# Delta-rule mixing stage: its decay totals get their own semaphore, and the norm vectors' wait moves to their readers

## The chip, the cores and the metric

One core of one Trainium2 chip runs the whole program as one launch. The metric is the device time of one execution in microseconds, the median of several runs. For the kernel before it is 3908.13 us (three runs, 3903.12 to 3909.04 us). About 0.2% of that, 7.8 us, is what a measurement of this kernel can tell from no change.

## What is computed

Two transformer-like blocks run one after the other on 1024 latent tokens (with 256 context tokens in the first). The change touches one part of the first block: a delta rule (RWKV-7) with 8 heads of width 64, scanned forwards and backwards over the 1280 tokens.

```python
def _rwkv7_scan(r, w, k, v, a, b, s0, reverse, emit):
    def step(s, inp):
        r_t, w_t, k_t, v_t, a_t, b_t = inp
        sa = jnp.einsum('bhvk,bhk->bhv', s, a_t)
        s = s * w_t[:, :, None, :] + sa[..., None] * b_t[:, :, None, :] + v_t[..., None] * k_t[:, :, None, :]
        y = jnp.einsum('bhvk,bhk->bhv', s, r_t) if emit else None
        return s, y
...
    mu = jnp.mean(y, axis=-1, keepdims=True)
    var = jnp.mean(jnp.square(y - mu), axis=-1, keepdims=True)
    yn = ((y - mu) * lax.rsqrt(var + RW_GN_EPS)).reshape(bsz, l, RW_WIDTH) * lnx_g + lnx_b
```

The kernel does not step through tokens. It works on chunks of 64 tokens, so the decay `w` of a whole chunk enters as one number per channel, the chunk's decay total. `lnx_g` and `lnx_b` are the scale and offset of the norm over the summed output of both directions.

## The kernel before, in words

The program is a row of stages, each with its own buffers and semaphores. At the end of a stage all engines meet at a barrier and GpSimd clears the stage's semaphores (`Stage.clear`, L116 to L120), so nothing of a stage starts before the last one has ended. The order of the stages is: modulation, the first projection, `rwkv_mix` (L972, tiles named `rwmix_...`), `hgrn_mix`, the output projection and the experts, then the second block.

`rwkv_mix` splits the 512 channels into four groups of 128 (two heads each). A group is a chain: it takes ten tiles of 128 tokens one after the other, because each tile's state `S` feeds the next. Inside a tile, the forward and the backward direction and the two 64-token chunks are worked together. A tile is a list of named steps (`slots`, L1018): "turn" (PE transposes the loaded keys and values), "lay" (ScalarE copies the turned values), "prod" and "masked" (products of keys and queries), "t0" and five levels "w", "t" (an inverse by doubling), then "as", "vn", "st" twice (the state update, once per chunk). `interleaved` (L1064) writes the four chains into every engine's instruction stream: chain u runs six steps behind chain u-1, and the streams are strictly in that order on every engine. Tiles of the second half also carry the norm steps, among them "res" (ScalarE, L1333, which reads `lnx`) and "gate" (GpSimd).

All loads stand in one queue, that of SP (L1124 to L1167). For tile 0 it issues `load(0, u)` for the four chains, ten DMAs each (L1132, L1136, L1137), then two DMAs of the decay totals `tot` (L1155, all four chains and all chunks at once, in rows of 20 floats), then `lnx_g` and `lnx_b` (L1156, L1157). These last four count up one semaphore, `once`. Then follow `load(1, u)`, and later loads, which wait until PE has finished with the buffer two tiles back. Each chain's loads count up the chain's own semaphore `loaded`, on which PE alone waits, in "turn" (L1182).

ScalarE, VectorE and GpSimd each wait for all four of the `once` DMAs before their first step (L1286, L1343, L1426). `tot` is first read by GpSimd in "as" (L1463, `faded`) and by VectorE in "st" (L1395), which waits for GpSimd's `faded`. `lnx` is read by ScalarE alone, in "res".

Of the kernel before, what the change touches and what calls it, by code (L numbers as in the profile page):

```python
# [14 lines left out]
P = 128  # L15
# [956 lines left out]
def rwkv_mix(nc, consts, rw, par, mix):  # L972

    GROUPS = QT
# [5 lines left out]
    with Stage(nc, "rwmix") as st:  # L980
# [16 lines left out]
        tot = st.sb("tot", [P, GROUPS, 2, 2 * TILES])  # L997
        lnx, eps = st.sb("lnx", [P, 2, QT]), st.sb("eps", [P, 1])
        ps = [st.psum(f"ps{u}", [P, 2, BANK]) for u in range(GROUPS)]
        once = st.sem("once")  # L1000
        loaded = [[st.sem(f"loaded{u}{z}") for z in range(2)] for u in range(GROUPS)]
        bg_loaded = [[st.sem(f"bg_loaded{u}{z}") for z in range(2)] for u in range(GROUPS)]
        stored = [st.sem(f"stored{u}") for u in range(GROUPS)]
# [120 lines left out]
        @block.sync  # L1124
        def _(sp):
            def load(n, u):
                z, rows = n % 2, slice(u * P, (u + 1) * P)
                PE.wait(sp, products[u], n - 2, "st1")
                for d in range(2):
                    a = tile_of(n, d)  # L1130
                    tk = slice(a * P, (a + 1) * P)
                    sp.dma_start(src[u][:, z, :, d, :], rw["abrk"][d, 0:3, rows, tk].rearrange("j p t -> p j t"))\  # L1132
                        .then_inc(loaded[u][z], 16)
                    for c in range(2):
                        tk = slice(a * P + c * HEAD, a * P + (c + 1) * HEAD)
                        sp.dma_start(kv[u][:, z, K, d, half(1 - c)], rw["k"][d, rows, tk]).then_inc(loaded[u][z], 16)  # L1136
                        sp.dma_start(kv[u][:, z, V, d, half(1 - c)], rw["v"][rows, tk]).then_inc(loaded[u][z], 16)  # L1137

            def load_gates(n, u):

                if second(n - 2):
                    PO.wait(sp, by_pool[u], n - 1, "gate")
                for d in range(2):
                    sp.dma_start(bg[u][:, n % 2, :, d * P:(d + 1) * P], rw["bg"][:, u * P:(u + 1) * P, latent_columns(n, d)]
                                 .rearrange("j p t -> p j t")).then_inc(bg_loaded[u][n % 2], 16)

            def store(n, u):
                PO.wait(sp, by_pool[u], n + 1, "gate")
                for d in range(2):
                    sp.dma_start(mix[u * P:(u + 1) * P, latent_columns(n, d)], res[u][:, d * P:(d + 1) * P]).then_inc(stored[u], 16)  # L1150

            for u in range(GROUPS):
                load(0, u)
            for d in range(2):
                sp.dma_start(tot[:, :, d, :], rw["tot"][d].rearrange("(u p) c -> p u c", p=P)).then_inc(once, 16)  # L1155
            sp.dma_start(lnx[:, 0, :], column(par["lnx_g"])).then_inc(once, 16)  # L1156
            sp.dma_start(lnx[:, 1, :], column(par["lnx_b"])).then_inc(once, 16)  # L1157
            for n in range(1, TILES + 3):
                for u in range(GROUPS):
                    if second(n - 3):  # L1160
                        store(n - 3, u)
                    if n < TILES:
                        load(n, u)
                    if second(n - 1) and n - 1 < TILES:
                        load_gates(n - 1, u)
            for u in range(GROUPS):
                sp.wait_ge(stored[u], 32 * (LAT_TILES // 2))  # L1167
# [115 lines left out]

        @block.scalar
        def _(act):
            act.wait_ge(once, 64)  # L1286

            def body(n, p, u, b):
                def to_inverse(at):
                    PE.wait(act, products[u], n, p)  # L1290
                    return nc.scalar.copy(T[u][:].rearrange("p (e h) t -> p h e t", h=2),
                                          both_banks(b, at, 1).rearrange("p h (e t) -> p h e t", e=2))

                if p == "turn":
                    PE.wait(act, products[u], n, p)
                    for side in range(2):
                        op = nc.scalar.copy(stacked_rows(bk[u], side, side), turned_rows(b, 0, 0, side))
                    op.then_inc(by_scalar[u], 1)
                elif p == "lay":
                    for side in range(2):  # L1300
                        op = nc.scalar.copy(stacked_rows(uv[u], side, 1 - side), turned_rows(b, 0, 2 * P, side))
                    op.then_inc(by_scalar[u], 1)
                elif p == "t0":
                    PE.wait(act, products[u], n, p)
                    nc.scalar.copy(T[u][:].rearrange("p k t -> p (k t)"), b[:, 0, span(TT_AT, 2 * P)]).then_inc(by_scalar[u], 1)
                elif p[0] == "w" and int(p[1]) > 1:
                    PE.wait(act, products[u], n, p)
                    nc.scalar.copy(TT[u][:].rearrange("p e c t -> p (e c t)"), b[:, 0, span(TT_AT, 2 * P)]).then_inc(by_scalar[u], 1)
                elif p[0] == "t":
                    if p == "t1":  # L1310
                        PE.wait(act, products[u], n, p)
                        for c in range(2):
                            nc.scalar.copy(zed[u][half(c)].rearrange("p s h t -> p (s h t)"), b[half(c), 1 - c, span(2 * P, 2 * P)])
                    to_inverse(T_AT).then_inc(by_scalar[u], 1)
                elif p[:2] == "vn":
                    s = int(p[2])
                    PE.wait(act, products[u], n, p)
                    for d in range(2):
                        rows = half(chunk_of(s, d))
                        op = nc.scalar.copy(uv[u][rows, d, s, :], b[rows, 0, span(NEW_AT, P)])  # L1320
                    op.then_inc(by_scalar[u], 1)
                elif p == "square":
                    DV.wait(act, by_vector[u], n, "mean")
                    nc.scalar.activation(sq[u][:], y2[u][:], ACT.Square).then_inc(by_scalar[u], 1)
                elif p == "root":
                    DV.wait(act, by_vector[u], n, "var")
                    nc.scalar.activation(stat[u][:, 2, :], stat[u][:, 1, :], ACT.Sqrt, bias=eps[:, 0:1], scale=1.0 / HEAD)\
                        .then_inc(by_scalar[u], 1)
                elif p == "res":
                    PE.wait(act, products[u], n, "t3" if n < TILES else "back")  # L1330
                    if second(n - 2):
                        act.wait_ge(stored[u], 32 * (n - 1 - CTX_TILES - LAT_TILES // 2))
                    nc.scalar.activation(res[u][:, :], b[:, 0, span(TT_AT, 2 * P)], ACT.Identity, bias=lnx[:, 1, u:u + 1],  # L1333
                                         scale=lnx[:, 0, u:u + 1]).then_inc(by_scalar[u], 1)

            interleaved(body)

        @block.vector
        def _(dve):
            nc.vector.memset(eps[:, :], RW_GN_EPS)  # L1340
            for u in range(GROUPS):
                nc.vector.memset(S[u][:, 0, 0], 0.0)
            dve.wait_ge(once, 64)  # L1343

            def body(n, p, u, b):
                z = n % 2

# [75 lines left out]

        @block.gpsimd
        def _(pool):
            pool.wait_ge(once, 64)  # L1426

            def body(n, p, u, b):
                z = n % 2

# [20 lines left out]
                elif p in ("w1", "w2"):  # L1451
                    PE.wait(pool, products[u], n, p)
                    level(int(p[1]) + 3)
                elif p[:2] == "as":
                    s = int(p[2])
                    if s == 0:
                        DV.wait(pool, by_vector[u], n - 1, "st1")
                    else:
                        DV.wait(pool, by_vector[u], n, "st0")
                    if s == 0 or n < LAST:  # L1460
                        for d in range(2):
                            a = 2 * tile_of(n, d) + chunk_of(s, d)
                            op = nc.gpsimd.tensor_tensor(faded[u][:, s, d, :], S[u][:, z, s, d, :],  # L1463
                                                         tot[:, u, d, a:a + 1].broadcast_to([P, HEAD]), ALU.mult)
                        op.then_inc(by_pool[u], 1)
                elif p == "gate":
                    AC.wait(pool, by_scalar[u], n, "res")
                    y = n - 1
                    pool.wait_ge(bg_loaded[u][y % 2], 32 * ((y - CTX_TILES - LAT_TILES // 2) // 2 + 1))
                    nc.gpsimd.tensor_tensor(res[u][:, :], res[u][:, :], bg[u][:, y % 2, 0], ALU.add)  # L1470
                    pool.drain()
                    nc.gpsimd.tensor_tensor(res[u][:, :], res[u][:, :], bg[u][:, y % 2, 1], ALU.mult).then_inc(by_pool[u], 1)
# [2500 lines left out]
```

## Time and profile before

| | |
|---|---|
| median of three runs | 3908.13 us (3903.12 to 3909.04) |
| the profiled execution | 3901.1 us, of which the span in the trace is 3899.1 us |
| mean granted TensorE clock | 0.931 of full speed |
| `rwkv_mix` in the span | about 773 to 1316 us |

Times below are microseconds from the start of the span. In a timeline each row gives a start, a duration, the engine, the line, what is written from what, how many instructions are merged in the row, and in brackets how long the engine sat idle before it and what ended that. "SPq" is SP's DMA queue: its duration is that of issuing. When a transfer has landed is told by the view of the DMA issues.

### The profile page before, as it was taken

The numbers are of one execution on the slowest core, as the hardware profiler recorded it, in microseconds if no ns is written. First come the engines' busy times: TensorE is split into PE (matmuls) and PEld (weight loads), VectorE is DVE, ScalarE is ACT, GpSimd is POOL, SyncE is SP. The second block draws the span as 40 slices with busy tenths as digits, with TensorE's granted clock in tenths as the row PEclk, the third lists the DMA queues.
The fourth block names the chain that finished last, engine by engine and source line by source line (L and its number), as shares of the span: only waits on it lengthen the run. The fifth ranks groups of instructions, "written<-read, shape, count | busy, mean of one in ns | idle before, by whom it ended". The sixth has DMA issues, their size and how long they took to land. (4 is left out here: it accounts for less than half of the span.)

```text
span 3899.1 us, 89429 instructions
## 1 busy us (share of the span) xinstructions
PE 3356.5 (86%) x33279; PEld 2271.0 (58%) x33279; DVE 2344.9 (60%) x4442; ACT 1917.0 (49%) x2977; POOL 802.1 (21%) x1086
## 2 busy tenths in 40 slices
PE   4999799668888697889989989998799999788689
PEld 0899789656666475533323333332377778666577
DVE  1688688735566475537757767775486663066631
ACT  0577576535555343217757667775322221066520
POOL 4000000046566100522212222221023233100000
PEclk7999899879999698989999999999899999898899
DMA  8354434422232437779899999953834223365352
GB/s 317 87 169 143 159 128 152 158 69 62 59 80 61 160 100 269 140 243 318 247 301 344 345 362 355 293 147 73 271 77 134 71 76 97 107 146 139 105 179 76
DMA packets 576426, 664.84 MB, mean 171 GB/s; under 512 B 117456, under 2 KB 481680, under 8 KB 572928
## 3 DMA queue, kind: packets, MB, share of 16 engines
q1 hardware_dynamic: 550736, 572.45, 46.0%
q0 software_dynamic: 25216, 86.62, 9.0%
q8 instruction: 272, 4.46, 0.5%
q14 instruction: 154, 1.26, 0.1%
q10 hardware_dynamic: 48, 0.05, 0.0%
HBM read 493.08 MB, written 165.94 MB: 169 GB/s over the span
## 5 line engine op out<-in xcount | busy, mean ns | idle before, releaser
L2596 PE MATMUL routed_p_gu<-routed_fixed,routed_x 128*32 128x512 f32 x3840 | 571.9, 599 | 0.0
L2596 PE MATMUL routed_p_gu<-moe_exp_w,routed_x 128*32 x1280 | 570.9, 599 | 0.7 <-DVE routed_fixed L2718 0.7
L2650 ACT COPY routed_fixed<-moe_exp_w 128x1024 f32 x320 | 332.5, 1047 | 224.9 <-DMA moe_exp_w<-in_exp_w_up_dram 96.6
L2718 DVE COPY routed_fixed<-moe_exp_w 128x1024 f32 x640 | 397.9, 680 | 50.3 <-DMA moe_exp_w<-in_exp_w_up_dram 43.9
L544 PE MATMUL front_ps<-front_a_high,front_w_high 128*128 128x320 f32 (+1 forms) x1120 | 363.8, 325 | 16.4 <-DVE front_w_low L797 13.5
L544 PE MATMUL front_ps<-front_a_high,front_w_low 128*128 128x320 f32 (+1 forms) x1120 | 354.7, 317 | 0.0
L544 PE MATMUL front_ps<-front_a_low,front_w_high 128*128 128x320 f32 (+1 forms) x1120 | 354.6, 317 | 0.0
L2596 PEld LDWEIGHTS routed_p_gu<-moe_exp_w,routed_x 128*32 128x32 f32 x1280 | 135.3, 111 | 356.2 <-issue 356.2
L3602 PE MATMUL pre_ps<-pre_a_high,pre_w_high 128*128 128x512 f32 x720 | 288.2, 400 | 13.5 <-ACT pre_xb L3749 6.9
L2730 DVE COPY routed_fixed<-routed_wd 128x1024 f32 x320 | 204.5, 699 | 156.5 <-PE routed_p_gu L2596 60.0
L2611 PE MATMUL routed_p_y<-routed_wd,routed_hT 128*32 x640 | 287.7, 592 | 3.4 <-DVE routed_fixed L2730 3.4
L2611 PE MATMUL routed_p_y<-routed_fixed,routed_hT 128*32 128x512 f32 x1920 | 288.8, 592 | 0.0
L3602 PE MATMUL pre_ps<-pre_a_high,pre_w_low 128*128 128x512 f32 x720 | 282.3, 392 | 0.0
L3602 PE MATMUL pre_ps<-pre_a_low,pre_w_high 128*128 128x512 f32 x720 | 282.2, 392 | 0.0
L2553 POOL DMA_INDIRECT total<-rw_mask,routed_yidx x80 | 127.0, 1588 | 736.6 <-ACT rw_mask L2667 603.4
L1437 POOL TENSOR_TENSOR rwmix_TT<-rwmix_at,rw_mask 64x128 f32<-64x128 f32 x160 | 72.4, 452 | 819.0 <-DVE rwmix_at L1359 802.0
L544 PEld LDWEIGHTS front_ps<-front_a_high,front_w_high 128*128 128x128 f32 x1120 | 214.2, 191 | 35.2 <-DVE front_w_low L797 18.0
L544 PEld LDWEIGHTS front_ps<-front_a_low,front_w_high 128*128 128x128 f32 x1120 | 214.1, 191 | 1.3
L544 PEld LDWEIGHTS front_ps<-front_a_high,front_w_low 128*128 128x128 f32 x1120 | 213.6, 191 | 0.0
L2661 ACT COPY routed_fixed<-routed_wd 128x1024 f32 x160 | 167.2, 1047 | 47.6 <-PE routed_p_gu L2596 43.6
L2611 PEld LDWEIGHTS routed_p_y<-routed_wd,routed_hT 128*32 128x32 f32 x640 | 70.3, 110 | 194.9 <-issue 194.9
L3602 PEld LDWEIGHTS pre_ps<-pre_a_high,pre_w_high 128*128 128x128 f32 x720 | 136.5, 190 | 46.6 <-issue 16.0
(543 smaller groups left out, 7484.8 us busy)
## 6 DMA issues: line engine op xcount, KB each, us to landing
moe_exp_w<-in_exp_w_gate_dram SPq DMA_DIRECT2D x64, 1024.0 KB, 12.9
moe_exp_w<-in_exp_w_up_dram SPq DMA_DIRECT2D x64, 1024.0 KB, 15.8
routed_wd<-in_exp_w_down_dram SPq DMA_DIRECT2D x64, 1024.0 KB, 14.7
front_wt<-in_w_in_dram SPq DMA_DIRECT2D x70, 512.0 KB, 4.4
mod_w<-in_w_mod_dram SPq DMA_DIRECT2D x24, 1024.0 KB, 18.2
pre_wt<-in_w_in_dram SPq DMA_DIRECT2D x44, 512.0 KB, 4.0
rw_abrk<-front_rb SPq DMA_DIRECT2D x64, 320.0 KB, 5.0
rwmix_src<-rw_abrk SPq DMA_DIRECT2D x80, 192.0 KB, 2.5
```

Source lines behind the costliest of these rows:

```text
L544: op = nc.tensor.matmul(ps[:, s % 2, c, 0:size], w_part[:, s % 2, k, :], a_part[:, k, first + c * size:first + (c + 1) * size], start=(k = ...
L1437: nc.gpsimd.tensor_tensor(TT[u][half(h), :, c, :], at[u][half(c), h::2, :], consts["rw_mask"][half(c), MASK_LEVEL, h::2, :], ALU.mult)
L2553: nc.gpsimd.indirect_dma_start(total, bass.IndirectOffsetOnAxis(ap=yidx[b % 2][:, :], axis=0), y[:, b % 2, :], None, compute_op=ALU.add).t ...
L2596: op = nc.tensor.matmul(p_gu[spot(s), :], x[:, b % 2, k, spot(s)], w, start=(k == 0), stop=(k == KD - 1))
L2611: op = nc.tensor.matmul(p_y[spot(s), h, :], hT[:, m, spot(s)], w, start=(m == 0), stop=(m == MT - 1))
L2650: nc.scalar.copy(fixed[:, place_of(b, c), 0, :], wgu[:, bass.ds(e % WS, 1), c * D:(c + 1) * D].rearrange("p o n -> p (o n)"))\
L2661: nc.scalar.copy(fixed[:, at, 0, :], wd[:, bass.ds(e % WD, 1), m, :].rearrange("p o n -> p (o n)"))\
L2718: op = nc.vector.tensor_copy(fixed[:, place_of(b, c), s - 1, :], wgu[:, bass.ds(es[s] % WS, 1), c * D:(c + 1) * D].rearrange("p o n -> p ( ...
L2730: op = nc.vector.tensor_copy(fixed[:, at, s - 1, :], wd[:, bass.ds(e % WD, 1), m, :].rearrange("p o n -> p (o n)"))
L3602: op = nc.tensor.matmul(ps[:, u, a:a + n], w_part[:, u, k, :], a_part[:, k, a:a + n], start=(k == 0 and j == 0), stop=(k == KD - 1 and j = ...
```

## The change

The loads of the decay totals are issued behind chain 0's loads of tile 0 instead of behind chain 3's, and count up a semaphore of their own, `totals`. The three waits at the start of ScalarE, VectorE and GpSimd go. GpSimd waits for `totals` in "as" ahead of `faded`, and ScalarE waits for `once` (now only the two `lnx` loads) in "res". VectorE gets no wait in their place, as its reader of `tot` already waits for `faded`.

```diff
-        once = st.sem("once")
+        once, totals = st.sem("once"), st.sem("totals")
...
-            for u in range(GROUPS):
+            load(0, 0)
+            for d in range(2):
+                sp.dma_start(tot[:, :, d, :], rw["tot"][d].rearrange("(u p) c -> p u c", p=P)).then_inc(totals, 16)
+            for u in range(1, GROUPS):
                 load(0, u)
-            for d in range(2):
-                sp.dma_start(tot[:, :, d, :], rw["tot"][d].rearrange("(u p) c -> p u c", p=P)).then_inc(once, 16)
             sp.dma_start(lnx[:, 0, :], column(par["lnx_g"])).then_inc(once, 16)
             sp.dma_start(lnx[:, 1, :], column(par["lnx_b"])).then_inc(once, 16)
...
         def _(act):
-            act.wait_ge(once, 64)
...
                 elif p == "res":
                     PE.wait(act, products[u], n, "t3" if n < TILES else "back")
+                    act.wait_ge(once, 32)
...
         def _(dve):
-            dve.wait_ge(once, 64)
...
         def _(pool):
-            pool.wait_ge(once, 64)
...
                     if s == 0 or n < LAST:
+                        pool.wait_ge(totals, 32)
                         for d in range(2):
```

SP's queue at the start of `rwkv_mix`, before: the end of chain 3's loads of tile 0, the four `once` loads, the start of tile 1's loads. In these rows a line number, the operation and what is moved are given.

```order
L1136 DMA rwmix_kv<-rw_abrk 128x64
L1137 DMA rwmix_kv<-rw_v 128x64
L1155 DMA rwmix_tot<-rw_tot 128x4x20 x2
L1156 DMA rwmix_lnx<-in_rw_lnx_g_dram 128x4x1
L1157 DMA rwmix_lnx<-in_rw_lnx_b_dram 128x4x1
L1132 DMA rwmix_src<-rw_abrk 128x3x128
```

The same queue now: first the end of chain 0's loads and the start of chain 1's, and below the dots the end of chain 3's loads and the start of tile 1's.

```order
L1137 DMA rwmix_kv<-rw_v 128x64
L1154 DMA rwmix_tot<-rw_tot 128x4x20 x2
L1132 DMA rwmix_src<-rw_abrk 128x3x128
...
L1137 DMA rwmix_kv<-rw_v 128x64
L1157 DMA rwmix_lnx<-in_rw_lnx_g_dram 128x4x1
L1158 DMA rwmix_lnx<-in_rw_lnx_b_dram 128x4x1
L1132 DMA rwmix_src<-rw_abrk 128x3x128
```

The two loads of `tot` moved past the thirty loads of chains 1 to 3; the `lnx` loads kept their place, and the queue is as long as before.

VectorE at the start of the stage, before, with the semaphores that an instruction waits for (`rwmix_products0` is PE's count for chain 0):

```order
L1340 MEMSET rwmix_eps 128x1
L1342 MEMSET rwmix_S 128x128 x4
L1366 COPY rwmix_bk<-rwmix_ps 64x256 [waits rwmix_products0,rwmix_once]
L1366 COPY rwmix_bk<-rwmix_ps 64x2x128
L1359 TENSOR_TENSOR rwmix_at<-rwmix_ps,rw_mask 64x2x2x64 [waits rwmix_products0]
```

And now:

```order
L1340 MEMSET rwmix_eps 128x1
L1342 MEMSET rwmix_S 128x128 x4
L1364 COPY rwmix_bk<-rwmix_ps 64x256 [waits rwmix_products0]
L1364 COPY rwmix_bk<-rwmix_ps 64x2x128
L1357 TENSOR_TENSOR rwmix_at<-rwmix_ps,rw_mask 64x2x2x64 [waits rwmix_products0]
```

The order is the same; the first copy waits for PE's transposes alone. ScalarE's first copy of the stage loses the same wait.

GpSimd around the first `faded` of chain 0 (chains 0 and 2 are in these rows), before:

```order
L1432 TENSOR_TENSOR rwmix_X<-rwmix_at,rw_mask 128x256 x3
L1463 TENSOR_TENSOR rwmix_faded<-rwmix_S,rwmix_tot 128x64 x2
L1432 TENSOR_TENSOR rwmix_X<-rwmix_at,rw_mask 128x256 [waits rwmix_products2]
L1463 TENSOR_TENSOR rwmix_faded<-rwmix_S,rwmix_tot 128x64 [waits rwmix_by_vector0]
L1463 TENSOR_TENSOR rwmix_faded<-rwmix_S,rwmix_tot 128x64
```

And now:

```order
L1428 TENSOR_TENSOR rwmix_X<-rwmix_at,rw_mask 128x256 x3
L1460 TENSOR_TENSOR rwmix_faded<-rwmix_S,rwmix_tot 128x64 [waits rwmix_totals]
L1460 TENSOR_TENSOR rwmix_faded<-rwmix_S,rwmix_tot 128x64
L1428 TENSOR_TENSOR rwmix_X<-rwmix_at,rw_mask 128x256 [waits rwmix_products2]
L1460 TENSOR_TENSOR rwmix_faded<-rwmix_S,rwmix_tot 128x64 [waits rwmix_totals,rwmix_by_vector0]
L1460 TENSOR_TENSOR rwmix_faded<-rwmix_S,rwmix_tot 128x64
```

Nothing changed places; each of the 76 pairs of `faded` now also waits for `totals`.

## Rows read from the trace of the kernel before

**Rows 1.** The profile's page, busy time, share of the span and count by engine.

```profile
PE 3356.5 (86%) x33279; PEld 2271.0 (58%) x33279; DVE 2344.9 (60%) x4442; ACT 1917.0 (49%) x2977; POOL 802.1 (21%) x1086
```

**Rows 2.** Waits, 764 to 800 us: who waited for whom, total us, times, longest.

```profile
ACT rwmix_bk L1297 <- DMA rwmix_lnx<-in_rw_lnx_b_dram: 37.8, 1, 37.8
...
DVE rwmix_bk L1366 <- DMA rwmix_lnx<-in_rw_lnx_b_dram: 22.6, 1, 22.6
...
PE rwmix_ps L1196 <- ACT rwmix_uv L1301: 17.0, 1, 17.0
```

**Rows 3.** Timeline of PE: "turn" and "prod" of chain 0, then later "turn" steps.

```profile
779.23 0.69 PE L1186 MATMUL rwmix_ps<-ident,rwmix_src 128*128 128x128 f32 x2 [29.86 <-DMA rwmix_kv<-rw_v]
779.71 1.06 PE L1186 MATMUL rwmix_ps<-ident,rwmix_kv 128*128 128x128 f32 x4
797.74 0.47 PE L1196 MATMUL rwmix_ps<-rwmix_src 64*64 64x128 f32 x1 [16.96 <-ACT rwmix_uv L1301]
...
804.66 0.63 PE L1186 MATMUL rwmix_ps<-ident,rwmix_src 128*128 128x128 f32 x2
...
818.01 0.64 PE L1186 MATMUL rwmix_ps<-ident,rwmix_src 128*128 128x128 f32 x2
...
840.02 0.44 PE L1186 MATMUL rwmix_ps<-ident,rwmix_src 128*128 128x128 f32 x2
```

**Rows 4.** Timelines of DVE and ACT: their first copies for chain 0.

```profile
796.17 0.86 DVE L1366 COPY rwmix_bk<-rwmix_ps 64x256 f32<-64x256 f32 x2 [22.63 <-DMA rwmix_lnx<-in_rw_lnx_b_dram]
...
796.94 0.74 ACT L1301 COPY rwmix_uv<-rwmix_ps 64x256 f32<-64x256 f32 x2
```

**Rows 5.** Line 1333, "res": count, ns min/median/max, first and last start.

```profile
L1333 ACT ACTIVATE rwmix_res<-rwmix_ps,rwmix_lnx x16: 564/571/581, 1157.2 to 1313.3; 128x256 f32<-128x256 f32 x16
```

**Rows 6.** Timeline of SP's queue, 772 to 840 us: issues, start and duration.

```profile
774.71 0.59 SPq L1137 DMA_DIRECT2D rwmix_kv<-rw_v  x1
...
782.15 0.43 SPq L1137 DMA_DIRECT2D rwmix_kv<-rw_v  x1
...
792.35 0.98 SPq L1155 DMA_DIRECT2D rwmix_tot<-rw_tot  x2
...
793.92 0.51 SPq L1157 DMA_DIRECT2D rwmix_lnx<-in_rw_lnx_b_dram  x1
...
814.74 0.43 SPq L1137 DMA_DIRECT2D rwmix_kv<-rw_v  x1
838.15 0.37 SPq L1132 DMA_DIRECT2D rwmix_src<-rw_abrk  x1
```

**Rows 7.** DMA issues, 770 to 800 us: count, KB each, median us to landing.

```profile
rwmix_kv<-rw_v SPq DMA_DIRECT2D x20, 32.0 KB, 2.0
rwmix_tot<-rw_tot SPq DMA_DIRECT2D x2, 40.0 KB, 2.1
```

**Rows 8.** Line 1186, all stage: PE and PEld idle for loads, us and times.

```profile
  DMA rwmix_kv<-rw_v: 60.2, 2
```

**Rows 9.** Line 1463, `faded`: count, ns min/median/max, first and last start.

```profile
L1463 POOL TENSOR_TENSOR rwmix_faded<-rwmix_S,rwmix_tot x152: 282/295/495, 832.0 to 1297.2; 128x64 f32<-128x64 f32 x152
```

**Rows 10.** Waits, 796 to 1325 us, between GpSimd's `faded` and VectorE's state.

```profile
DVE rwmix_S L1395 <- POOL rwmix_faded L1463: 19.4, 16, 2.6
...
POOL rwmix_faded L1463 <- DVE rwmix_S L1395: 9.6, 14, 1.0
```

**Rows 11.** Timeline at the stage's end: GpSimd's last step, next stage's first load.

```profile
1314.81 0.72 POOL L1472 TENSOR_TENSOR rwmix_res<-rwmix_res,rwmix_bg 128x256 f32<-128x256 f32 x1
1320.93 0.37 SPq L1557 DMA_DIRECT2D hgmix_src<-hg_kh  x1
```

**Rows 12.** Line 1366: ns min/median/max of the copies, first and last start.

```profile
L1366 DVE COPY rwmix_bk<-rwmix_ps x80: 402/424/428, 796.2 to 1262.6; 64x256 f32<-64x256 f32 x80
```

**Rows 13.** Two stretches: busy us of PE, PEld, DVE, ACT, POOL, PEclk, DMA share, GB/s.

```profile
797.00:814.00 17.00, 9.57 (x154) 7.97 (x154) 4.52 (x13) 4.13 (x12) 6.03 (x10) 0.50 0.52 133
814.00:840.00 26.00, 19.52 (x522) 15.41 (x522) 12.51 (x36) 12.61 (x37) 14.01 (x26) 0.92 0.06 14
```

## The prediction, made before the change was run

> **What bounds the kernel now.** I read the page first. PE is busy for 86% of the span [rows 1], but that is a mean over stages, and the change lies in one stage, at its start. Since a barrier stands behind every stage, time saved in this one moves all later work forward, unless the stage gives it back before its end. So the question is what ends last at the start of the delta-rule stage, and whether that delay reaches the stage's end.
>
> The waits between 764 and 800 us answer the first half [rows 2]. ScalarE and VectorE both sit idle until the `lnx_b` load has landed, which is the last of the four loads behind the old semaphore, and PE then waits 17.0 us for ScalarE's copy. The timeline shows the order: PE starts chain 0's transposes at 779.23 us and is through with them at 779.71 + 1.06 = 780.77 us; its next work starts at 797.74 us [rows 3]. In between nothing computes. VectorE and ScalarE could have copied from 780.8 us on, but start at 796.17 us [rows 4]. They wait for a load that ScalarE first uses at 1157.2 us [rows 5].
>
> The SP queue says why that load is late: it is issued at 793.92 us, behind the loads of all four chains [rows 6], and needs some 2 us to land [rows 7]. Chain 0's own last load was issued at 774.71 us [rows 6].
>
> **The change part by part.**
>
> *The three early waits go.* A copy can start some 0.06 us after what it waits for: ScalarE's copy ends at 796.94 + 0.74 = 797.68 us [rows 4], and PE starts on it at 797.74 us [rows 3]. So the first copies would start at 780.77 + 0.06 = 780.83 us instead of 796.17 us: 15.34 us sooner. GpSimd's own wait costs nothing today, since its first step needs VectorE's `at`, which comes later still; it moves along.
>
> *The `tot` loads move in front of chains 1 to 3.* Issuing both takes 0.98 us [rows 6], so these chains' loads come 0.98 us later. Nothing waits for that: chain 1's "turn" stood at 804.66 us [rows 3] and would stand at 789.32 us. Its last load was issued at 782.15 us [rows 6]. Chain 0 needed 779.23 - 774.71 = 4.52 us from its last issue to its first transpose; with that, chain 1's data is there at 782.15 + 4.52 + 0.98 = 787.65 us, 1.7 us before it is wanted. Chain 2 has more room: its loads come some 5 us after chain 1's (two chains between 782.15 and 792.35 us [rows 6]), its "turn" 13.35 us after (818.01 against 804.66 us [rows 3]), and so on for chain 3. Chain 0 stays ahead of the move.
>
> Here a rule speaks against the change. The `tot` rows are short: 20 floats, 80 bytes each. In the trace they landed in 2.1 us, no slower than the 2.0 us of the other small loads [rows 7]. The Trainium skill ("DMA: Bandwidth & Descriptors", section Specifications) puts line rate at 512 bytes or more and says that below it the DMA engines read, modify and write. By that rule, if the two loads held up the queue behind them by another full landing, 2.1 us, chain 1 would be ready at 789.75 us, 0.4 us late, and the gain would be 14.7 us; by the row it stays whole.
>
> *The later loads* keep their times, since the queue is as long as before. Tile 1's are all issued by 814.74 + 0.43 = 815.17 us [rows 6], chain 0's first, and chain 0's next "turn" moves from 840.02 us [rows 3] to 824.68 us. The first load of tile 2 waits for PE's release and was issued at 838.15 us [rows 6]; it would move to 822.81 us, 7.6 us after the queue is free. In the whole stage PE never waits for a load after the first one: the 60.2 us are that wait alone, counted once for PE and once for its weight loads [rows 8].
>
> *The waits that are added.* GpSimd gets one ahead of each of 76 pairs of `faded` (152 instructions [rows 9]), ScalarE one ahead of each of 16 "res" [rows 5]. None will find its data missing: `tot` would be issued from 774.71 + 0.59 = 775.3 us on [rows 6] and land at about 775.3 + 0.98 + 2.1 = 778.4 us, the first `faded` moves from 832.0 us [rows 9] to 816.7 us; `lnx` lands before 797 us, "res" is hundreds of us later. What is left is the price of passing a wait that is met. The trace shows none; the nearest row is the 0.06 us of a release above. On the path it can lie only where GpSimd was idle for VectorE (14 times) or VectorE for GpSimd (16 times) [rows 10]: 30 x 0.06 = 1.8 us, and 92 x 0.06 = 5.5 us if every one were on the path. The lower end is 0, for an engine that idles for its other semaphore can pass a met one meanwhile. I take 0.1 us, near that end, since in all these places the engine does idle for another one. The Trainium skill ("Perfetto Trace Analysis", Identifying Dependency Chains) says that an instruction that waits for several engines may get separate wait instructions ahead of it; by that all but chain 0 to 3's first would be instructions of their own on GpSimd, which is the 5.5 us end and not the sum.
>
> *One more semaphore* is cleared at the stage's end. The old stage has 37 (1 + 8 + 8 + 4 + 16), and from GpSimd's last step (1315.53 us) to the next stage's first load (1320.93 us) [rows 11] are 5.4 us, so one costs at most 0.15 us; I take 0.1.
>
> *Early work beside the loads.* Chain 0 will now compute while all of the queue's loads run. VectorE's copies take 402 to 428 ns in the whole stage [rows 12], with DMA at a share of 0.52 or of 0.06 [rows 13], so this slows nothing.
>
> Sum: 15.34 - 0.1 - 0.1 = 15.1 us. The profiled execution (3901.1 us) would take 3886.0 us. It stands 7.0 us under the median of the runs, so for the median I forecast 3908.1 - 15.1 = **3893.0 us**, 0.39% less. About 0.2% (7.8 us) can be told from no change.
>
> **The rivals.**
>
> *Chain 1's loads come late.* PE's stream is in order, so a late "turn" of chain 1 stops chain 0 too. For it: the room is 1.7 us by the slow estimate. Against: the rows of landing. Each us beyond 1.7 costs one; with 5 us of delay the gain is some 12 us, 3896 us. The Trainium skill's rule on short rows, above, points here. Chance 0.05.
>
> *The gain is given back inside the stage.* PE's granted clock is 0.50 when this work starts and 0.92 only in the stretch from 814 us [rows 13]. If it rises with the clock time and not with the work, the stretch behind would run at the low level too: 19.52 us of PE work at 0.92 would take 19.52 x 0.92 / 0.50 = 35.9 us, up to 16.4 us more, and with all of it on the path nothing is left: 3900 to 3909 us. Against it: the level rose while PE worked. In the other direction, if the shorter pause lets it rise at once, half of the 9.57 us of PE work before 814 us goes, 4.8 us: 3888 us. Chance of the loss 0.06.
>
> *Slower.* All later stages run 15 us sooner, and their clock may fall at other places. It would have to cost the 15.1 us and 7.8 us more, 23 us; where PE bounds a stage, the low level costs half of its stretch, so 46 us more of it, in the experts above all. From there on the kernel is slower, at 3916 us and up. Nothing in the rows asks for it, and three runs of the kernel before lie within 5.9 us. Chance 0.02.
>
> *The change does not do it.* If a first copy still waited for all four loads, 3908 us. The instruction order shows the wait gone on both engines. Chance 0.01.
>
> **How the numbers follow.** The forecast keeps 0.86. Faster by over 0.2% are it and chain 1's case: 0.91. Within 0.2%: 0.07. Slower: 0.02. The range takes in the 4.8 us above and a spread of some 3 us of the runs below, and above it 5.5 us of waits and the milder losses: 3885 to 3900 us.
>
> **What would show it.** VectorE's and ScalarE's first copies some 10 us after the stage's first issue, started by PE and not by a DMA; PE's 17.0 us wait down to about 1.6 us; chain 1's "turn" 8.5 us after; the stage some 15 us shorter. Wrong would be: PE waiting for a load in a second "turn", GpSimd waiting for `tot`, or a stage that is shorter while the total is not.

## The result, and the profile after

The changed kernel takes **3882.7 us** (median of 5 runs, 3875.1 to 3889.6). The kernel before takes 3904.8 us (5 runs, 3902.8 to 3909.0, the three known before among them). The ratio is 0.9946 [0.9932, 0.9961]: faster by 22.1 us between the medians, 0.54%. Forecast were 15.1 us, and the range ended at 3885 us: the direction came as expected, the size lies outside the range.

The profiled executions come closer to the forecast. That of the changed kernel took 3886.2 us, where 3886.0 us was forecast. So the two executions that have a trace differ by the amount that was worked out. In part that is luck, as the stages below show: a larger gain in one stage and losses in others happen to add up to it. The other 7 us between the medians have to be looked for between executions, and the experiments below are about that.

**The start of the stage.** The view of waits, 764 to 800 us, of the kernel after (who waited for whom: us in total, times, longest) answers to [rows 2]:

```profile
PE rwmix_ps L1187 <- DMA rwmix_kv<-rw_v: 29.7, 1, 29.7
ACT rwmix_bk L1296 <- PE rwmix_ps L1187: 23.2, 2, 22.3
DVE rwmix_eps L1340 <- PEq L120: 11.4, 1, 11.4
DVE rwmix_bk L1364 <- PE rwmix_ps L1187: 11.1, 2, 7.1
...
PE rwmix_ps L1197 <- ACT rwmix_uv L1300: 1.6, 1, 1.6
```

No engine waits for `lnx` or `tot` any more. What ends last is now PE's wait for chain 0's own loads, and VectorE and ScalarE wait for PE's transposes alone. PE's wait for ScalarE's copy fell from 17.0 us [rows 2] to 1.6 us. The timelines of SP, PE and VectorE (start, duration, engine, line, operation, idle before and its releaser) show the same in order of time and answer to [rows 3, 4, 6]:

```profile
774.43 0.37 SPq L1132 DMA_DIRECT2D rwmix_src<-rw_abrk  x1
...
778.75 0.43 SPq L1137 DMA_DIRECT2D rwmix_kv<-rw_v  x1
779.23 0.98 SPq L1154 DMA_DIRECT2D rwmix_tot<-rw_tot  x2
```

```profile
780.67 0.69 PE L1187 MATMUL rwmix_ps<-ident,rwmix_src 128*128 128x128 f32 x2 [29.68 <-DMA rwmix_kv<-rw_v]
781.15 1.06 PE L1187 MATMUL rwmix_ps<-ident,rwmix_kv 128*128 128x128 f32 x4
783.81 0.47 PE L1197 MATMUL rwmix_ps<-rwmix_src 64*64 64x128 f32 x1 [1.60 <-ACT rwmix_uv L1300]
...
790.67 0.64 PE L1187 MATMUL rwmix_ps<-ident,rwmix_src 128*128 128x128 f32 x2
```

```profile
782.24 0.86 DVE L1364 COPY rwmix_bk<-rwmix_ps 64x256 f32<-64x256 f32 x2 [7.10 <-PE rwmix_ps L1187]
...
792.20 0.86 DVE L1364 COPY rwmix_bk<-rwmix_ps 64x256 f32<-64x256 f32 x2 [4.04 <-PE rwmix_ps L1187]
...
1109.83 0.85 DVE L1364 COPY rwmix_bk<-rwmix_ps 64x256 f32<-64x256 f32 x2
```

The stage begins at a slightly other time in every execution, so places are counted from its first DMA issue: 774.43 us here, and the first row below for the kernel before. VectorE's first copy stands 782.24 - 774.43 = 7.81 us behind it, where it stood 796.17 - 772.82 = 23.35 us before: **15.54 us sooner**. Of the kernel before, the timelines of SP and of VectorE far into the stage:

```profile
772.82 0.37 SPq L1132 DMA_DIRECT2D rwmix_src<-rw_abrk  x1
...
777.29 0.43 SPq L1137 DMA_DIRECT2D rwmix_kv<-rw_v  x1
```

```profile
1123.19 0.84 DVE L1366 COPY rwmix_bk<-rwmix_ps 64x256 f32<-64x256 f32 x2
```

This copy is the 29th "turn" (tile 7, chain 0) in both kernels: 350.37 us behind the first issue before, 1109.83 - 774.43 = 335.40 us after, still **14.97 us sooner**. The lead lives through the stage.

**The stages.** The view of windows (stretch, its length, busy us of PE, PEld, DVE, ACT and POOL with counts, PEclk, DMA share, GB/s), of the kernel before and then after: the delta-rule stage, the two stages behind it, and the projection of the second block.

```profile
772.50:1320.60 548.10, 423.63 (x11904) 337.69 (x11904) 296.57 (x869) 284.10 (x849) 304.49 (x584) 0.92 0.25 63
1320.60:1478.90 158.30, 119.75 (x2952) 98.06 (x2952) 104.36 (x379) 57.95 (x78) 0.00 (x0) 0.86 0.49 159
1478.90:1659.20 180.30, 146.70 (x670) 113.41 (x670) 99.15 (x307) 52.73 (x68) 51.33 (x52) 0.91 0.78 215
2727.40:3390.20 662.80, 601.83 (x2416) 456.05 (x2416) 350.33 (x252) 157.95 (x174) 173.46 (x93) 0.96 0.38 115
```

```profile
774.10:1300.90 526.80, 418.46 (x11904) 333.95 (x11904) 296.03 (x869) 284.05 (x849) 304.96 (x584) 0.94 0.26 65
1300.90:1466.60 165.70, 125.51 (x2952) 103.22 (x2952) 104.48 (x379) 57.94 (x78) 0.00 (x0) 0.81 0.47 152
1466.60:1652.20 185.60, 148.18 (x670) 114.12 (x670) 99.43 (x307) 52.76 (x68) 51.29 (x52) 0.90 0.79 209
2717.80:3374.10 656.30, 597.77 (x2416) 454.32 (x2416) 348.13 (x252) 157.99 (x174) 175.46 (x93) 0.96 0.38 116
```

The delta-rule stage is 21.3 us shorter, not 15. The next two stages, which the change does not touch, are 7.4 and 5.3 us longer, and the projection, not touched either, is 6.5 us shorter. Over the whole span 14.7 us are left (3899.1 and 3884.4 us). The stage behind the delta rule was granted 0.81 and not 0.86, and its length goes with that; for the other two the column says nothing. In the delta-rule stage the lead was 15.0 us at the 29th "turn" and is 21.3 us at the end, so the extra 6 us fall behind it. Windows of the kernel before and then after: the body at the same times, and the stage from VectorE's last "turn" copy to its end, which is the same work in both (890 matmuls):

```profile
840.00:1270.00 430.00, 359.83 (x10520) 288.50 (x10516) 257.82 (x759) 246.65 (x739) 266.98 (x520) 0.99 0.25 65
1262.13:1320.93 58.80, 38.37 (x890) 28.92 (x890) 26.89 (x75) 25.10 (x75) 22.91 (x39) 0.70 0.07 20
```

```profile
840.00:1270.00 430.00, 359.48 (x10618) 287.89 (x10614) 258.87 (x762) 249.07 (x748) 269.33 (x520) 1.00 0.25 64
1247.61:1301.28 53.67, 31.89 (x890) 23.93 (x890) 26.59 (x75) 25.02 (x75) 22.79 (x39) 0.87 0.08 22
```

At 1.00 the body runs at the upper level of 2.4 GHz; behind the last "turn" the kernel before was granted 0.70 on the mean and took 58.80 us, the one after 0.87 and 53.67 us. So most of the extra 6 us lies there. A trace thus holds two things: a lead of 15 us that the change makes, and a clock that falls at other places in each execution, beside which single stages move by 5 to 7 us either way.

**Theories.** *A:* the change is worth the 15 us of its start, and what a pair of executions or a set of five shows beyond that is the clock's scatter. *B:* the change also makes the clock fall later or rise sooner in a way that repeats, worth 7 us more. *C:* part of the gain comes from the other parts of the change: the moved `tot` loads, the added waits.

### The profile page after: what moved, and what is told of

Its sections match the earlier page's. It is cut to its first block and busy times, and to the rows that moved or that the text cites. A ratio compares the mean times of both kernels' runs of the same rounds, so it can differ in the third digit from the quotient of the medians.

```text
span 3884.4 us, 89501 instructions
## 1 busy us (share of the span) xinstructions
PE 3355.1 (86%) x33279; PEld 2271.1 (58%) x33279; DVE 2342.8 (60%) x4442; ACT 1917.6 (49%) x2977; POOL 805.0 (21%) x1086
## 5 line engine op out<-in xcount | busy, mean ns | idle before, releaser
L2608 PEld LDWEIGHTS routed_p_y<-routed_wd,routed_hT 128*32 128x32 f32 x640 | 70.6, 110 | 196.3 <-issue 196.3
L3599 PEld LDWEIGHTS pre_ps<-pre_a_high,pre_w_high 128*128 128x128 f32 x720 | 136.2, 189 | 46.5 <-issue 16.1
```

Of the source, the lines that this page charges most:

```text
L2608: op = nc.tensor.matmul(p_y[spot(s), h, :], hT[:, m, spot(s)], w, start=(m == 0), stop=(m == MT - 1))
L3599: op = nc.tensor.matmul(ps[:, u, a:a + n], w_part[:, u, k, :], a_part[:, k, a:a + n], start=(k == 0 and j == 0), stop=(k == KD - 1 and j = ...
```

## The experiments

In the first sitting went the kernels before and after again and two variants of the change. Each was compared with the kernel before on the same chip.

**The kernel before against itself**, no edit.

> The kernel before, unchanged, as a measure of how far one kernel stands from itself and for a second trace of it. Theory A (the change is worth its 15 us at the start of the stage, and the rest of the 22 us is the granted clock falling differently from run to run): ratio 1.000 within 0.002, and stages outside the delta rule differ between the two traces of the same kernel by 5 to 7 us, as they do between before and after. Theory B (the change itself gains some 7 us more, by a steadier clock in the stage's last tiles or behind it): the two traces of before agree within 2 us in every stage, and both show the clock low for some 90 us in the delta-rule stage.

Measured: 3909.4 us (12 runs, 3903.7 to 3915.6) against 3908.9 us (17 runs, 3900.8 to 3920.6); ratio 1.0003 [0.9992, 1.0014]. The traced execution, in the view of windows over the delta-rule stage:

```profile
773.80:1327.00 553.20, 426.66 (x11904) 340.40 (x11904) 297.11 (x869) 284.29 (x849) 303.77 (x584) 0.91 0.25 62
```

The same code takes 553.2 us here and 548.1 us above, and the two stages behind it took 161.6 and 184.6 us against 158.3 and 180.3. A difference of 3 to 5 us in a stage needs no change of the code. B had the two traces within 2 us of each other in every stage, and that did not come.

**The changed kernel again**, no edit.

> The changed kernel once more. Theory A: over many runs the gain closes in on 15 us (ratio 0.9961), with runs 10 us apart; its second trace shows another total of low clock in the delta-rule stage than 59 us. Theory B: 22 us again (ratio 0.9944), and the delta-rule stage again some 21 us shorter than before, with the clock low for some 60 us in it.

Measured: 3888.6 us (6 runs, 3885.0 to 3892.4), ratio 0.9954 [0.994, 0.9968]. The gain is 20.3 us between the medians, and the interval of the ratio leaves 12.5 to 23.5 us, which holds both 15 and 22. The traced stage took 526.7 us from its first issue to the next stage's first load, as short as in the first trace. With the runs of the first set the changed kernel has 11 runs with a mean of 3885.5 us; the kernel before has 64 in all sittings, with a mean of 3907.7 us. That is 22.2 us, with an interval (two standard errors) of 3.6. By themselves these two speak for B.

**The `tot` loads back behind all chains, on their own semaphore.**

```diff
-            load(0, 0)
+            for u in range(GROUPS):
+                load(0, u)
             for d in range(2):
                 sp.dma_start(tot[:, :, d, :], ...).then_inc(totals, 16)
-            for u in range(1, GROUPS):
-                load(0, u)
```

> The waits at their readers as in the change, but the loads of the totals back behind chain 3's. Totals would land about 20 us after the first copy, the first reader comes some 36 us after it. Theory A and B: no difference from the changed kernel (the first copy again some 8 us after the stage's first issue), since moving the loads does nothing that the readers notice. Rival (moving the loads is what counts): GpSimd waits for the totals in its first step that reads them, and some of the 15 us come back.

Measured: 3891.8 us (6 runs, 3882.5 to 3898.8), ratio 0.9956 [0.994, 0.9973]. The first copy stands 784.24 - 776.10 = 8.14 us behind the first issue. The loads are issued at 795.73 us and GpSimd's first `faded` starts at 821.5 us without a wait for them:

```profile
795.73 0.98 SPq L1155 DMA_DIRECT2D rwmix_tot<-rw_tot  x2
```

```profile
821.50 0.54 POOL L1459 TENSOR_TENSOR rwmix_faded<-rwmix_S,rwmix_tot 128x64 f32<-128x64 f32 x2
```

So the move of the loads does nothing that can be seen: over 25 us lie between their issue behind all chains and their first reader. The gain is that of the waits.

**The added waits taken out of the loops**, one wait for `tot` at the start of GpSimd and VectorE.

```diff
@@ vector
+            dve.wait_ge(totals, 32)
@@ gpsimd
+            pool.wait_ge(totals, 32)
             def body(n, p, u, b):
...
                     if s == 0 or n < LAST:
-                        pool.wait_ge(totals, 32)
```

> The totals early as in the change, but waited for once, at the start of VectorE and GpSimd, and not in each of 76 steps. Theory A and B: the first copies again some 8 us after the stage's first issue, because the totals land before PE's first transposes are done; within 1 us of the changed kernel in the stage. Rival (the 76 added waits cost 0.06 us each): the stage 2 to 5 us shorter than the changed kernel's.

Measured: 3891.0 us (6 runs, 3887.3 to 3898.9), ratio 0.996 [0.9945, 0.9975], not faster than the changed kernel. From chain 0's first copy to its second, a tile later, VectorE needs 828.49 - 782.10 = 46.39 us; the changed kernel of the same sitting, with the waits, 826.65 - 780.15 = 46.50 us. Only two of the waits lie in that stretch. Up to the 29th "turn" there are 50 of them, and without them it takes 1111.42 - 782.10 = 329.3 us, with them 1106.89 - 780.15 = 326.7 us: not less, where the rival would have saved some 3 us. Theory C falls: no other part of the change adds or costs anything that can be seen.

The second sitting gave one engine its early wait back, tried a shorter start, and cut the kernel behind the stage. A third repeated the cut kernels and brought the clock up earlier.

**ScalarE alone waits early for `lnx`.**

```diff
         def _(act):
+            act.wait_ge(once, 32)
...
-                    act.wait_ge(once, 32)
```

> One part of the change undone: ScalarE again waits for the norm vectors before its first step, VectorE and GpSimd do not. All theories: VectorE copies some 8 us after the stage's first issue, but ScalarE only some 23 us after it, and PE's products wait for ScalarE, so all 15 us are lost; ratio 1.000, the second chain's transposes at their old distance of 32 us from the stage's first issue. Rival (each engine's wait has its own share of the 15 us): a part of the gain stays.

Measured: 3904.9 us (10 runs, 3895.9 to 3916.8), ratio 0.9999 [0.9988, 1.0009]. Timelines of VectorE, of ScalarE and of PE:

```profile
784.32 0.86 DVE L1365 COPY rwmix_bk<-rwmix_ps 64x256 f32<-64x256 f32 x2 [7.08 <-PE rwmix_ps L1187]
```

```profile
799.74 0.74 ACT L1298 COPY rwmix_bk<-rwmix_ps 64x256 f32<-64x256 f32 x2 [37.68 <-DMA rwmix_lnx<-in_rw_lnx_b_dram]
```

```profile
801.31 0.47 PE L1197 MATMUL rwmix_ps<-rwmix_src 64*64 64x128 f32 x1 [17.02 <-ACT rwmix_uv L1302]
...
808.17 0.63 PE L1187 MATMUL rwmix_ps<-ident,rwmix_src 128*128 128x128 f32 x2
```

VectorE copies as early as in the changed kernel, ScalarE 23.2 us behind the first issue (776.53 us). PE again waits 17.0 us for ScalarE, chain 1's "turn" stands 31.6 us behind the first issue as it did before (31.8), and the whole gain is gone, to within some 4 us. Here everything of the change is in place but one wait of one engine; this is the run that shows the cause. VectorE or GpSimd alone with its early wait was not run.

**Chain 0's second half issued from ScalarE's queue**, so that its ten loads go out in half the time.

```diff
-                for d in range(2):
+                for d in range(1 if n + u == 0 else 2):
...
@@ scalar, ahead of body
...
+            act.dma_start(src[0][:, 0, :, 1, :], ...).then_inc(loaded[0][0], 16)
+            for c in range(2):
...
+                act.dma_start(kv[0][:, 0, K, 1, half(1 - c)], ...).then_inc(loaded[0][0], 16)
+                act.dma_start(kv[0][:, 0, V, 1, half(1 - c)], ...).then_inc(loaded[0][0], 16)
```

> The changed kernel, with the five loads of chain 0's backward direction issued by ScalarE beside SP's five. If the issuing of ten loads in one queue is what the first copy now waits for, it starts some 2.4 us sooner (five issues at 0.47 us), 5.5 us after the stage's first issue, and the stage is 2.4 us shorter as far as the clock lets it be seen. If the transfers themselves are the limit, it stays at 8 us. In the whole kernel's time 2.4 us are hardly to be seen.

Measured: 3895.0 us (7 runs, 3879.6 to 3896.3), ratio 0.9961 [0.9947, 0.9975], and a first copy 783.53 - 775.63 = 7.90 us behind the first issue: the second of the two cases, no gain. The view of DMA issues over chain 0's loads (KB each, median us to landing), here and then in the changed kernel:

```profile
rwmix_src<-rw_abrk ACTq DMA_DIRECT2D x1, 192.0 KB, 3.2
...
rwmix_kv<-rw_v ACTq DMA_DIRECT2D x2, 32.0 KB, 3.8
```

```profile
rwmix_src<-rw_abrk SPq DMA_DIRECT2D x2, 192.0 KB, 2.4
...
rwmix_kv<-rw_v SPq DMA_DIRECT2D x4, 32.0 KB, 2.1
```

The last of the ten is issued 2.3 us sooner (1.99 us behind the first, not 4.32), but a load takes up to 1.7 us longer, and PE starts 6.33 us behind the first issue, where it started 6.24. The Trainium skill ("DMA: Bandwidth & Descriptors", section Rules for kernel authors) says that spreading loads over issuing engines saves issue time alone, since they share the same DMA engines; the trace agrees, and here even the issue time saved was lost at the landing.

**The kernels cut behind the stage.** Both kernels were run without the stages behind the delta rule (the input is copied to the output in their place), so that later stages can't add scatter. They were run in two sittings, before and after side by side.

```diff
-    hgrn_mix(nc, consts, hg, {"norm_g": i["hg_norm_g"][0]}, mix)
-    moe_block(nc, consts, i, s)
...
-        second_block(nc, consts, i, s, out)
+        with Stage(nc, "end") as st:
+            ...
+                sp.dma_start(out[0], i["x"][0]).then_inc(copied, 16)
```

> The kernel before up to the end of the delta-rule stage; everything behind it is left out and the input is copied to the output. About 1330 us, with nothing of the later stages' clock in it. Its time is the base for the next run. Runs some 5 us apart, since the clock still falls differently inside the stage.

> The changed kernel, cut in the same way. Theory A (worth the 15 us of the start, the rest is the clock from run to run): the median 15 us below that of the cut kernel before, give or take 3. Theory B (the stage itself gains some 5 us more, by the clock in its last tiles): 20 us below it or more.

> The cut kernel before once more, on whatever chip this is, so that with the first set ten or more runs stand on either side. Theory A: about 1338 us.

> The cut changed kernel once more. What this tells apart: the first set gave 12.4 us between the medians and 13.6 us between the means, with 4 us of uncertainty, while whole kernels gave 17 to 24 us. Theory A: again 12 to 16 us, so the stage is worth the prediction's 15 us less what the later rise of the clock takes back, and the rest is scatter of whole runs. Theory B: 18 us or more here, so the first set was a poor draw and the stage itself holds what the whole kernel showed.

Measured: 1337.2 and 1340.9 us before (5 runs each; ratios to the whole kernel before 0.3428 [0.342, 0.3437] and 0.3429 [0.3419, 0.3438]), 1324.9 and 1321.8 us after (0.339 [0.3384, 0.3397] and 0.338 [0.337, 0.3391]). The first pair of medians differs by 12.4 us, the second by 19.1 us, with the same two kernels on another chip. By the marks set beforehand the first pair spoke for A and the second, at 18 us or more, for B. All 10 runs against 10: means of 1339.7 and 1323.2 us, a gain of **16.5 us with an interval of 3.7**. That holds A's 15 us and not the 22 us of the whole kernel; 18 to 20 us it does not exclude.

**The clock warmed at the start**, in the cut kernel and in the whole one: 68 transposes into a bank that nothing reads yet keep PE busy while it would wait for chain 0's loads and copies.

```diff
+                def keep_busy(count):
+                    for k in range(count):
+                        nc.tensor.transpose(ps[GROUPS - 1][:, k % 2, span(0, P)], ...)
+                if p == "turn" and n == 0 and u == 0:
+                    keep_busy(40)
...
+                    if n == 0 and u == 0:
+                        keep_busy(28)
```

> The cut changed kernel with 68 PE transposes of the identity added, into a PSUM bank that nothing uses yet: 40 while PE waits for chain 0's first loads, 28 behind chain 0's products. They compute nothing that is used. In the traces the granted clock rises some 30 us after the first copy with the change and 18 us after it before, which seems to take back 2 to 3 us. If that reading is right, the clock is at its full level within the first copies here, the second tile of chain 0 starts its transposes 2 to 6 us sooner than in the cut changed kernel, measured from the stage's first issue, and the stage is as much shorter. If the low clock at the start costs nothing (the engines wait for one another, not for PE), the second tile keeps its time, 54.4 us from the first issue to VectorE's copy.

> The same added transposes in the whole changed kernel. If the clock's late rise costs 2 to 6 us, 2 to 6 us under the changed kernel, ratio to the kernel before 0.994 to 0.9955; else as the changed kernel.

The view of windows behind the first copy, of the changed kernel, of the cut one warmed, and of the whole one warmed:

```profile
782.20:812.70 30.50, 19.98 (x328) 16.23 (x330) 9.52 (x24) 10.20 (x28) 11.64 (x20) 0.50 0.51 125
```

```profile
782.00:790.00 8.00, 5.54 (x81) 4.99 (x84) 2.90 (x9) 1.63 (x6) 3.90 (x8) 1.00 0.53 132
790.00:812.00 22.00, 15.42 (x364) 12.52 (x356) 8.77 (x23) 9.20 (x26) 9.04 (x16) 0.77 0.50 120
```

```profile
784.00:814.00 30.00, 21.23 (x436) 17.48 (x438) 12.09 (x32) 10.74 (x30) 13.37 (x23) 0.83 0.48 116
```

The edit does what it should: PE is granted 1.00 for 8 us behind the first copy in the cut kernel, 0.83 over 30 us in the whole one, where the changed kernel had 0.50. VectorE's copy of the second tile comes 53.5 us behind the first issue in the cut kernel and 50.8 us in the whole one, 0.9 and 3.6 us sooner than the 54.4 us without the added transposes: one of the two lies in the expected 2 to 6 us. The 29th "turn" comes 2.2 us sooner in the cut kernel (333.1 us) and 5.6 us sooner in the whole one (1105.67 - 775.84 = 329.8 us). In the time little of it is to be seen. Cut: 1323.9 us (5 runs, 1318.6 to 1326.9; ratio to the whole kernel before 0.3385 [0.3376, 0.3393]), by the means 0.5 us less than the 10 runs of the cut changed kernel, with an interval of 4.1. Whole: 3884.6 us (7 runs, 3880.4 to 3903.9), ratio 0.9946 [0.9926, 0.9965], no better than the changed kernel's first set. So by these two executions the low clock at the start costs some 2 to 6 us up to the 29th "turn", and the scatter behind it covers them.

## Why the prediction was right in its mechanism and outside its range

**What bounded the start, and the sum.** Right. The first copies came 15.54 us sooner where 15.34 were worked out, and were started by PE. One wait put back on ScalarE brought the old time back (ratio 0.9999). The sign "some 10 us after the stage's first issue" was loose: the prediction's own times give 780.83 - 772.82 = 8.0 us, and 7.81 us were measured. The profiled executions differ by 14.9 us, against 15.1, which is closer than two single traces warrant.

**The move of `tot`.** Right in its price of nothing, wrong in its working. The prediction took 774.71 us for chain 0's last issue. That is its fifth of ten; the last one stands at 777.29 us. Chain 0 thus needed 1.94 us from its last issue to its first transpose, not 4.52, and chain 1's room was 785.07 against 789.32 us, 4.2 us and not 1.7. The slip made the rival of late loads look closer than it was; in the trace after, PE waits for no load in the second "turn" (790.67 us). Of the Trainium skill's rule on short rows no cost is seen here: with the `tot` loads in front or behind, the start is the same to 0.3 us (7.81 and 8.14 us). The comparison of landings in the prediction was no test of that rule, since the rows of the other small loads are short as well (64 floats, 256 bytes).

**The added waits and the semaphore.** The waits were taken at 0.1 us, and bounded at 5.5. The run without them is no faster up to the 29th "turn" (329.3 against 326.7 us), so the choice near the lower end was right. The semaphore was taken at 0.1 us, and at most 0.15. From the start of GpSimd's last step to the next stage's first load the two whole traces of the kernel before took 6.12 and 6.11 us, the traces of six whole kernels with one more semaphore (the changed one twice and its variants without added transposes) 6.28 to 6.30 us: 0.17 us, a little over the bound.

**The clock as a rival.** Half right. In the kernel before, PE ran at 0.50 from its first product at 797.7 us to 814 us [rows 13]; in the changed one it ran at 0.50 from 783.8 us to 812.7 us (the view of windows above). Counted from the first copy, the rise thus came later (30 us behind it, not 18): in these two executions it did not follow the work alone. But it took little back: the lead of 15.5 us at the first copy is 15.0 us at the 29th here, and 13.1 and 16.1 us in the two pairs of cut kernels (348.4 - 335.3 and 351.4 - 335.3 us). The rival's price of 16 us was far too high. The opposite case, 4.8 us from a clock that rises at once, did not come either.

**The step that failed** is in the numbers, not in the mechanism: "The range takes in the 4.8 us above and a spread of some 3 us of the runs below". The 15.1 us were worked out for one execution, and carried over to medians as if both kernels' executions stood alike to theirs. They don't: the traced execution of before stood 7.0 us under the median shown, that of after 3.5 us over its own. The three runs shown lay within 5.9 us, and 64 runs of that kernel have a standard deviation of 4.5 us, 30 runs of the changed kernel and its three equal variants (`tot` late, waits at the start, two queues) one of 6.1 us. A median of five runs then lies some 3 us from its middle either way, and the difference of two such medians some 4. A low end of 3885 us, 8 us under the forecast, had to hold the shorter pause's 4.8 us too, and left 3 for all this. The base moved too: 3893.0 us counts from the 3908.1 us of three runs, and with two more runs the kernel before stood at 3904.8 us. From there the same 15.1 us give 3889.7 us, so 3.3 of the 10.3 us by which the forecast missed are the base's. Scatter of this size covers a gain of 22.1 us from two sets of five. It does not cover the 18.5 us of all runs below, with an interval of 2.5: some 3 us of gain are missing from the sum, and no run shows which term they belong to.

**What is settled and what stays open.** Five ways to measure the change, which share some of their runs, give 14.9 us (the two traces), 16.5 with an interval of 3.7 (cut), 22.2 with 3.6 (the same code, 11 runs), 15.0 with 5.1 (two queues) and 18.5 with 2.5 (all 30 runs with the same start; 18.6 when each set is compared within its sitting). The stage itself, from its first issue to the next stage's first load, took 548.1, 553.2 and 538.9 us where a first copy waits for `lnx`, and 526.9, 526.7, 536.6, 530.2 and 534.5 us where none does: means of 546.7 and 530.9, 15.8 us apart, with single traces 10 to 14 us apart among the same kind. The four traces of the cut kernels without added transposes fit in (542.8 and 549.9 us before, 536.3 and 527.9 us after, up to the copy of the input that stands behind the stage).

These twelve traces can be split at the 29th "turn". It stands 347.7 to 353.5 us behind the first issue in the five that wait for `lnx` on an engine's first copy, and 334.7 to 337.5 us in the seven that don't: means of 350.3 and 335.5, a lead of 14.8 us. From there to the end both kinds take the same on the mean, 196.3 and 195.8 us, and both spread over 8 to 10 us, from 191 us at a granted clock of 0.95 to 201 us at 0.88. The windows of two of them, with ScalarE's early wait and with `tot` late, go against the two kernels above:

```profile
1124.21:1315.42 191.21, 144.40 (x4144) 114.60 (x4140) 117.50 (x340) 106.79 (x318) 114.06 (x210) 0.95 0.22 57
```

```profile
1111.34:1312.68 201.34, 154.64 (x4144) 122.84 (x4140) 118.90 (x340) 107.01 (x318) 113.07 (x210) 0.88 0.21 54
```

So up to the 29th "turn" the stage gives what A says, and the 6 us behind it in the first pair of traces belong to those two executions and not to the change. B's 7 us are not shown by the stages or the cut kernels. Nor do the traces show them behind the stage: from the next stage's first load to the end the whole kernels took 2579.6 us on the mean in three traces with the early wait and 2582.9 us in five without. A gain of some 3 us beyond the 15 is still suggested by the 30 runs and is not explained. No version clearly beat the changed kernel.

## What to carry to other kernels

Wait for a load where it is first read, on every engine that takes part in the start: one early wait, on ScalarE, held the stage and gave back the whole gain. An early wait on a shared semaphore lasts until the latest of its loads has landed, here a norm vector that was used 360 us later. A sum made from one trace predicted the lead inside the stage to 0.3 us; a range for medians needs the scatter of many runs, and a stage of 540 us alone can move by 5 to 14 us from one execution to the next, most of it with where the clock falls.

## What the runs showed that was not expected

Two issuing queues did not bring chain 0's data sooner: 2.3 us saved at issuing were lost as landing rose from 2.1 to up to 3.8 us. The granted clock in the same code fell differently from execution to execution, most of all in the tail of the stage, where PE thins out (0.70 and 0.87 on the mean in the two tails above). And a clock that was brought to its upper level at the start moved the 29th "turn" forward by 2.2 and 5.6 us without moving the total by an amount that could be told from none.
